# A two-layer hybrid backbone with a mixture of experts: the second place of the expert order gets 64 slots and is filled by rank, and the list of experts by rank is made earlier

### What does this kernel compute?

```
aff = sigmoid(tok @ w_router)                       # 16 experts
g_sel = best of 4 groups (sum of its two best biased scores)
e_idx = the two best experts in that group;  w_sel = their aff, normalized to sum 1
for each expert e and the tokens sent to it:
    hb = silu(xb @ w_gate[e]) * (xb @ w_up[e])      # 1024 x 1024 each
    y  = hb @ w_down[e]                             # 1024 x 1024
out[token] = sum over its two experts of w * y
```

### What was edited?

Place 1 becomes an N place in both layers: the strings of kinds are written anew with the same number of W and N (layer 0: W N WWN WWN WWN WWWNN, layer 1: WNWWN WWNWN WWNWNN). Only expert 0 is fixed; place 1 is filled by rank, like all others of its kind. So `place[1]` can be made only when the ranks and the slots are known: it moves behind the row numbers, and `slots_of` finds the slots of the expert that holds the place's rank. The list `of_rank` moves from `ranks` to right behind the rank; SP waits for it ahead of place 1's first load, where it waited ahead of place 2's before. GpSimd gathers place 1's rows in halves of 64. The numbers in the waits for `routed` are adjusted. TensorE's `place_first` is not changed.

```diff
@@
 FEW = 64
 TOKENS = 4 * P
 NOBODY = 1 << 20
-KINDS = ["WWN" * 4 + "WWNN", "WWNWN" * 2 + "WWNWNN"]
-FIXED = {0: 0, 1: 1}
+KINDS = ["WN" + "WWN" * 3 + "WWWNN", "WNWWN" + "WWNWN" + "WWNWNN"]
+FIXED = {0: 0}
 W_OFF = {"q": 0, "kv": 512, "f": 768, "v": 1280, "x1": 1792, "x2": 2304, "ga": 2816, "gf": 3840, "gh": 4864}
 ROWS_PER_PART = 64
@@
                     if e not in stands:
                         if len(stands) == len(FIXED):
-                            sp.wait_ge(routed, 4 * l + 3)
+                            sp.wait_ge(routed, 4 * l + 1)
                         r = rank_at(l, e)
                         stands[e] = sp.value_load(of_rank[0:1, r:r + 1], min_val=0, max_val=NE - 1)
                     return stands[e]
@@
                 for b in range(2):
                     pool.wait_ge(h2_stored[b], 16 * (T_BEFORE[l] + len(T)) // 2)
                 pool.wait_ge(second_idx, l + 1)
-                pool.indirect_dma_start(xs[:, 1, :], None, h2_of[l][:, :],
-                                        bass.IndirectOffsetOnAxis(ap=idx_over[:, 0:1], axis=0)).then_inc(xs_loaded[1], 16)
-                pool.wait_ge(routed, 4 * l + 2)
+                h2_halves = h2_of[l].rearrange("t (h n) -> (t h) n", h=2)
+                if wide(l, 1):
+                    pool.indirect_dma_start(xs[:, 1, :], None, h2_of[l][:, :],
+                                            bass.IndirectOffsetOnAxis(ap=idx_over[:, 0:1], axis=0)).then_inc(xs_loaded[1], 16)
+                else:
+                    pool.indirect_dma_start(xs[:, 1, 0:CH], None, h2_halves,
+                                            bass.IndirectOffsetOnAxis(ap=idx_over[:, 0:1], axis=0)).then_inc(xs_loaded[1], 16)
+                pool.wait_ge(routed, 4 * l + 3)
                 for tb in T:
                     for i2 in range(2):
                         pool.indirect_dma_start(row_tok_of[l][:, :], bass.IndirectOffsetOnAxis(ap=idx_tok[:, i2, tb:tb + 1], axis=0),
@@
                 nc.gpsimd.tensor_scalar(idx_few[:, :, :], idx_few[:, :, :], 2.0, upper, ALU.mult, ALU.add).then_inc(halved, 1)
                 pool.wait_ge(halved, l + 1)
                 pool.wait_ge(weighed, 2 * l + 2)
-                h2_halves = h2_of[l].rearrange("t (h n) -> (t h) n", h=2)
                 ys_halves = ys_dram.rearrange("t (h n) -> (t h) n", h=2)
                 last_row = len(T) * P - 1
                 for e in range(2, NE + 2 if l + 1 < DEPTH else NE + 1):
@@
                 b = take(("cnt", l))
                 nc.vector.tensor_copy(r(11), b[:, 0:w16]).then_inc(dve_took, 1)
                 dve.wait_ge(dve_took, took[0])
-                for e in range(2):
-                    link(nc.vector.scalar_tensor_tensor(out=rt1[:, 5 + e, 0:nt], in0=r16(11)[:, :, e], scalar=1.0,
-                                                        in1=r16(9)[:, :, e], op0=ALU.add, op1=ALU.mult))
-                    TT(place[e][:, 0:nt, :], slot_no.unsqueeze(1).broadcast_to([P, nt, P]),
-                       rt1[:, 5 + e, 0:nt].unsqueeze(2).broadcast_to([P, nt, P]), ALU.is_equal).then_inc(placed, 1)
+                link(nc.vector.scalar_tensor_tensor(out=rt1[:, 5, 0:nt], in0=r16(11)[:, :, 0], scalar=1.0,
+                                                    in1=r16(9)[:, :, 0], op0=ALU.add, op1=ALU.mult))
+                TT(place[0][:, 0:nt, :], slot_no.unsqueeze(1).broadcast_to([P, nt, P]),
+                   rt1[:, 5, 0:nt].unsqueeze(2).broadcast_to([P, nt, P]), ALU.is_equal).then_inc(placed, 1)
                 b = take(("tot", l))
                 rows_in = rt4[:, 0, 0:NE]
@@
                                                     in1=const[:, K_ORD:K_END], op0=ALU.mult, op1=ALU.add))
                 link(TT(wins, along(key), across(key), ALU.is_gt))
                 link(nc.vector.tensor_reduce(rank, wins, AX.X, ALU.add))
+                link(TT(wins, along(rank), across(iota), ALU.is_equal))
+                link(TT(wins, wins, along(iota), ALU.mult))
+                link(nc.vector.tensor_reduce(held, wins, AX.X, ALU.add))
+                nc.vector.tensor_copy(of_rank[:, :], held).then_inc(routed, 1)
                 if "N" in KINDS[l]:
                     link(nc.vector.tensor_scalar(few, rank, KINDS[l].count("W") - 0.5, float(P - FEW), ALU.is_gt, ALU.mult))
                     link(nc.vector.scalar_tensor_tensor(out=r16(13), in0=r16(11), scalar=FEW - 0.5,
@@
                     nc.vector.tensor_scalar(idx_tok[:, i2, 0:nt], rt1[:, 2 + i2, 0:nt], -1.0, None, ALU.add)\
                         .then_inc(routed, 1)
+                def slots_of(e, at):
+
+                    link(nc.vector.tensor_scalar(held, rank, float(rank_at(l, e)), 1000.0, ALU.not_equal, ALU.mult))
+                    link(nc.vector.scalar_tensor_tensor(out=r(14), in0=r(11), scalar=1.0, in1=r(9), op0=ALU.add, op1=ALU.mult))
+                    link(TT(r16(14), r16(14), held.unsqueeze(1).broadcast_to([P, nt, NE]), ALU.add))
+                    link(nc.vector.tensor_reduce(rt1[:, at, 0:nt], r16(14), AX.X, ALU.min))
+
+                slots_of(1, 6)
+                width = P if wide(l, 1) else FEW
+                for at in range(0, P, width):
+                    t = TT(place[1][:, 0:nt, at:at + width], slot_no[:, 0:width].unsqueeze(1).broadcast_to([P, nt, width]),
+                           rt1[:, 6, 0:nt].unsqueeze(2).broadcast_to([P, nt, width]), ALU.is_equal)
+                    if at + width < P:
+                        link(t)
+                t.then_inc(placed, 1)
+
                 def ranks():
-                    link(TT(wins, along(rank), across(iota), ALU.is_equal))
-                    link(TT(wins, wins, along(iota), ALU.mult))
-                    link(nc.vector.tensor_reduce(held, wins, AX.X, ALU.add))
-                    nc.vector.tensor_copy(of_rank[:, :], held).then_inc(routed, 1)
                     if "N" in KINDS[l]:
                         link(TT(rows_in, rows_in, few, ALU.add))
                     nc.vector.tensor_reduce(most[:, :], rows_in, AX.X, ALU.max).then_inc(routed, 1)
@@
                 low(0, 1)
                 dve.wait_ge(second_mm, l + 1)
-                nc.vector.tensor_copy(idx_over[:, 0:1], bank[MOD_BANK][:, 0:1]).then_inc(second_idx, 1)
+                if wide(l, 1):
+                    nc.vector.tensor_copy(idx_over[:, 0:1], bank[MOD_BANK][:, 0:1]).then_inc(second_idx, 1)
+                else:
+                    nc.vector.tensor_scalar(idx_over[:, 0:1], bank[MOD_BANK][:, 0:1], 2.0, upper, ALU.mult, ALU.add)\
+                        .then_inc(second_idx, 1)
                 def shares():
@@
                     link(TT(r16(13), r16(12), rt1[:, 2, 0:nt].unsqueeze(2).broadcast_to([P, nt, NE]), ALU.is_equal))
                     yield
                     if l + 1 == DEPTH:
-                        link(nc.vector.tensor_scalar(held, rank, float(rank_at(l, NE - 1)), 1000.0, ALU.not_equal, ALU.mult))
-                        link(nc.vector.scalar_tensor_tensor(out=r(1), in0=r(11), scalar=1.0, in1=r(9), op0=ALU.add,
-                                                            op1=ALU.mult))
-                        link(TT(r16(1), r16(1), held.unsqueeze(1).broadcast_to([P, nt, NE]), ALU.add))
-                        link(nc.vector.tensor_reduce(rt1[:, 7, 0:nt], r16(1), AX.X, ALU.min))
-                        link(nc.vector.scalar_tensor_tensor(out=r(2), in0=r(1), scalar=P + 0.5, in1=r(10), op0=ALU.is_gt,
+                        slots_of(NE - 1, 7)
+                        link(nc.vector.scalar_tensor_tensor(out=r(2), in0=r(14), scalar=P + 0.5, in1=r(10), op0=ALU.is_gt,
                                                             op1=ALU.mult))
                         link(TT(r(3), r(10), r(2), ALU.subtract))
                         link(nc.vector.tensor_reduce(rt1[:, 6, 0:nt], r16(3), AX.X, ALU.add))
@@
                     if l + 1 == DEPTH:
                         pe.wait_ge(last_shared, nt if wide(l, NE - 1) else 2 * nt)
-                        pe.wait_ge(xt_lo, wide_before(l, 2))
+                        if wide(l, 1):
+                            pe.wait_ge(xt_lo, wide_before(l, 2))
+                        else:
+                            pe.wait_ge(xt_hi, banks_before(l, 2))
                         for k in range(nt):
                             ins = turn(bank[0][:, k * P:(k + 1) * P], last_share[:, k, :], 1)
                         ins.then_inc(last_mm, 1)
```

### What did one profiled run look like?

The page is one execution under the profiler, slowest core; times in us unless marked ns, Lnnn a source line. Parts: engine busy times, 40 slices in busy tenths (PEclk is TensorE's granted clock), DMA queues, the critical chain, the costliest instruction groups (busy, mean ns, idle before and its releaser), DMA issues.

```text
span 1919.1 us, 22542 instructions
## 1 busy us (share of the span) xinstructions
PE 1822.1 (95%) x8664; PEld 1301.7 (68%) x8664; DVE 1338.0 (70%) x1535; ACT 846.8 (44%) x939; POOL 225.6 (12%) x260
## 2 busy tenths in 40 slices
PE   6999999999999999999999898999999999989995
PEld 2788657787888676767674477578776666657651
DVE  4677579898779676767672688778786566657633
ACT  2323632222337555555552344534455355545521
POOL 2000110112014101010100200100120101010100
PEclk9999999999999999999999999999999999999998
DMA  9766525668379999999999877286699999999997
GB/s 356 262 239 225 160 97 156 233 234 296 116 281 345 421 420 415 421 417 410 412 410 407 341 258 261 74 272 232 220 376 368 420 420 400 422 409 400 407 419 288
DMA packets 130813, 610.27 MB, mean 318 GB/s; under 512 B 17059, under 2 KB 19311, under 8 KB 74512
## 3 DMA queue, kind: packets, MB, share of 16 engines
q1 hardware_dynamic: 101496, 503.62, 66.9%
q0 software_dynamic: 26256, 100.41, 14.8%
q10 hardware_dynamic: 2952, 4.77, 0.7%
HBM read 593.78 MB, written 27.59 MB: 324 GB/s over the span
## 4 chain that ended last, share of the span: by engine, by line
PE 67%; DMA 13%; DVE 13%; ACT 4%; issue 2%; SPq 1%; POOL 0%; ACTq 0%; DVEq 0%; POOLq 0%
PE bank L2647 56%; DMA ring<-in_w_exp_down_dram 8%; PE bank L3140 6%; DVE work L1773 4%; DMA work<-hp_dram 2%; PE bank L2667 2%; DVE ring L1773 2%; DVE w_lo L1773 2%; ACT w_hi L1628 2%; DMA ring<-in_w_mod_dram 1%; DVE m_lo L1773 1%; PE bank L2657 1%; PE bank L2930 1%; DMA work<-in_w_mod_dram 1%; DMA x<-in_ctx_dram 1%
## 5 line engine op out<-in xcount | busy, mean ns | idle before, releaser
L1773 DVE TENSOR_TENSOR w_lo<-ring,w_hi 128x2048 fp32r<-128x2048 f32 x228 | 519.5, 2290 | 197.7 <-ACT w_hi L1628 196.8
L1628 ACT ACTIVATE w_hi<-ring 128x2048 fp32r<-128x2048 f32 x228 | 435.7, 1918 | 180.4 <-PE bank L2647 125.2
L2647 PE MATMUL bank<-w_hi,xsT_hi 128*128 128x512 f32 x608 | 238.6, 392 | 11.2 <-DVE w_lo L1773 9.5
L1352 ACT ACTIVATE m_hi<-ring 128x1024 fp32r<-128x1024 f32 (+1 forms) x128 | 129.9, 1031 | 265.3 <-PE bank L2647 219.7
L2647 PE MATMUL bank<-w_lo,xsT_hi 128*128 128x512 f32 x608 | 236.9, 390 | 0.0
L1773 DVE TENSOR_TENSOR m_lo<-ring,m_hi 128x1024 fp32r<-128x1024 f32 (+1 forms) x128 | 148.9, 1188 | 58.2 <-ACT m_hi L1352 56.7
L2647 PE MATMUL bank<-w_hi,xsT_lo 128*128 128x512 f32 x608 | 187.4, 389 | 0.0
L2647 PE MATMUL bank<-m_lo,hT_hi 128*128 128x512 f32 (+1 forms) x496 | 187.2, 377 | 0.0
L3140 PE MATMUL bank<-ring,mixed 128*64 128x512 f32 x832 | 181.5, 594 | 0.2 <-DMA ring<-in_w_exp_up_dram 0.2
L2647 PE MATMUL bank<-m_hi,hT_hi 128*128 128x512 f32 (+1 forms) x448 | 171.1, 382 | 8.4 <-DVE m_lo L1773 6.6
L2647 PE MATMUL bank<-m_hi,hT_lo 128*128 128x512 f32 (+1 forms) x400 | 149.7, 374 | 0.0
(11 more groups left out here) (328 smaller groups left out, 2787.4 us busy)
## 6 DMA issues: line engine op xcount, KB each, us to landing
ring<-in_w_exp_gate_dram SPq DMA_DIRECT2D x128, 1024.0 KB, 12.4
ring<-in_w_exp_up_dram SPq DMA_DIRECT2D x128, 1024.0 KB, 12.9
ring<-in_w_exp_down_dram SPq DMA_DIRECT2D x128, 1024.0 KB, 12.3
ring<-in_w_in_dram SPq DMA_DIRECT2D x44, 1024.0 KB, 7.4
work<-in_w_mod_dram POOLq DMA_DIRECT2D x40, 1024.0 KB, 5.3
work<-hp_dram SPq DMA_DIRECT2D x54, 256.0 KB, 4.6
work<-mod_dram POOLq DMA_DIRECT2D x8, 1024.0 KB, 9.5
ring<-in_w_out_dram SPq DMA_DIRECT2D x8, 1024.0 KB, 5.3
```

The source lines that it names most:

```text
L1352: nc.scalar.activation(high_of(key, q)[:, 0:n], ring[:, cols], ACT.Copy).then_inc(split_hi, 1)
L1628: nc.scalar.activation(w_hi[:, n % N_HIGH, :], raw(slot_of(n)), ACT.Copy).then_inc(hi_done, 1)
L1773: return nc.vector.tensor_tensor(o, a, b, op)
L2647: return nc.tensor.matmul(o, a, b, start=first, stop=last)
```

### How long did it take before?

| | |
|---|---|
| time before, median of 3 runs | 1918.2 us (1914.2 to 1919.38) |
| the profiled execution: its time, its span | 1920.84 us, 1919.1 us |
| TensorE, VectorE, ScalarE, GpSimd busy | 95%, 70%, 44%, 12% of the span |
| moved by DMA | 610.27 MB, mean 318 GB/s |
| the weights of the experts | 384 loads of 1024 KB |

### What was expected?

The prediction took the DMA weight stream to bound the expert stages; +6.3 − 1.2 us in layer 0 and +4.7 − 6.6 in layer 1 gave +3.2 on 1918.2, said as 1921 us, range 1912 to 1928.

### What happened to the run time?

Run time stayed within half a per cent, up by 0.40%.

The changed kernel took 1923.47 us (median of 6 runs, 1921.82 to 1926.5) beside 1917.0 us for the kernel before (6 runs): ratio 1.0040, interval 1.0029 to 1.0051. In a second comparison on another chip the ratio was 1.0049 (1.0030 to 1.0067). It is slower: by 7.7 and 9.4 us by the ratios, by 6.5 and 10.1 us by the medians.

A forecast was written before the change was run, and what follows sets the result against it.

The forecast's parts named there:

- rival 1: Both expert stages: delay kept, only the DMA's idle share returns, +8.2 us, 1926 us; chance 0.30.
- no change: Whole kernel: time within 0.3%, 1912.4 to 1924.0 us; chance 0.53.
- Routing: VectorE and TensorE ahead of the expert stages: later second place delays the first expert 4.3 us (layer 0), 2.75 (layer 1).
- The clock: TensorE idle 4.2 us ahead of the token matmuls: clock falls to 1.2 GHz in both layers, 2.0 us each.
- What the order gives back, layer 1: 6.6 us: Layer 1's expert stage: DMA at 421 GB/s behind the earlier 64-slot expert, 43.2 us in place of 49.8.
- The 3.5 us that I held possible: Layer 1's expert stage: smaller gain if few quarters in flight let the DMA reach only 393 GB/s.
- The sum: Both layers: +5.1 us in layer 0 and −1.9 in layer 1, together +3.2 us.
- layer 0's 1.2 us: Layer 0's expert stage: time taken back by the earlier 64-slot expert, at most 5.6 us.
- neither part is absorbed later: Both layers: DMA full to each layer's end, so delay and gain both stay in the time.
- The ends of the stages: Both layers' DMA-bound ends: +5 us in layer 0 and, on its own, −2 us in layer 1.
- GpSimd: Layer 0, gather for the third place: about 2.7 us later, at 603.6 us, covered since TensorE needs it not before 617.

The follow-up runs named there:

- half first: Changed kernel with both halves of place 0's rows turned on TensorE before the wait for the second place; ratio 1.0010 to the kernel before.
- order alone: Kernel before with the new order of places, place 1 having 64 slots but keeping fixed expert 1; ratios 0.9982 and 0.9989 to the kernel before.
- place 0 first: Changed kernel with place 0's work moved ahead of the waits for the second place on TensorE and VectorE; ratio 1.0003 to the kernel before.
- 17 products: Changed kernel with 17 products without use on TensorE ahead of the wait for the second place; 1930.14 us, ratio 1.0077 to the kernel before.
- 8 products: Changed kernel with 8 products without use on TensorE ahead of the wait for the second place; 1926.83 us, ratio 1.0054 to the kernel before.
- old order: Changed kernel with the old order of 128-slot and 64-slot places, so the delay without the new order; 1924.56 us, ratio 1.0046 to the kernel before.
- list back: Changed kernel with the list of experts by rank made beside the first expert again, behind the row numbers; ratio 1.0042 to the kernel before.

### Why the prediction came out as it did

The measured 1923.47 us lies inside the range, midway between the forecast (1921) and rival 1 (1926). By the ratios, 1.0040 and 1.0049, it is rival 1 (8.2 us, 1.0043), not the forecast (3.2 us, 1.0017), and the likeliest class, no change, was not met: 1923.47 us lies under its end of 1924.0, but that counts from the three runs' 1918.2, and beside the kernel before it is 0.4% slower, outside 0.3%. So the number fell into the range because the range took in rival 1, and because two errors partly cancel: the order gave less than forecast, and the late starts cost less than they measure. Point by point:

- **Routing.** Right. What follows the second place on VectorE starts at 564.59 and 1403.53 us; on the clock of the kernel before that is 564.59 + 2.39 = 566.98 (forecast 567.1) and 1403.53 + 1.10 = 1404.63 (1404.75). The half stood behind it, as "half first" shows.
- **The clock.** Right. It fell in both pauses. Starts moved by 6.55 and 5.0 us (forecast 6.3 and 4.7), and with the clock kept up by 4.35 and 2.87, so the fall cost 2.2 and 2.1 us (taken 2.0); the rest of the delay is that of the sum, 4.3 and 2.75.
- **What the order gives back, layer 1: 6.6 us.** This step failed. It said that from the earlier 64-slot expert on "the DMA need not wait", and of what follows that "from there it is full". The stretch behind that expert did go at 420 GB/s, also in the changed kernel (421), so rival 1's reason, that a share of 0.96 is true occupation, is wrong too. But the low stretch came back two experts later, at 386 to 392 GB/s over 50 us, because the order moves the pair of 128-slot experts and doesn't remove it. By the stages of "order alone" layer 1 got 3.5 to 3.9 us back in place of 6.6. The 3.5 us that I held possible come near by chance: they were argued from the few quarters in flight, not from a second low stretch. I had compared the strings only up to their second place.
- **The sum.** The order alone gave 2.1 to 3.5 us in both layers together by the ratios, in place of 7.8; layer 0's 1.2 us was not too much (1.8 to 3.8 by the stages). Under the delay the time shows nothing of it that can be told. The delay without the new order cost 8.8 us (6.3 to 11.3) of its 11.9 us of later starts (6.9 and 4.9); so "neither part is absorbed later" is wrong as well, in the direction that helps. Nor is the stream full to each layer's end: in the kernel before, too, it moves only 393 GB/s from 350 to 400 us after layer 1's counts. The ends of the stages, forecast +5 and −2 us, came at +2.0 to +3.2 and +0.8 to +3.6.
- **GpSimd.** Covered in the changed kernel, as said: no matmul waited for place 2's rows. But the gather came 3.5 us earlier after the counts, not 2.7 later: its chain began 2.5 us later and then ran faster, with 13.6 us for the eight scatters (before 17.4) and 0.29 for the index arithmetic (2.84). That was luck, and the cover was thin: "place 0 first", with the first expert 6.4 us earlier and that chain later, lost 5.31 us there.

Not settled: how much of the order's gain survives under the delay (1.0046 without it, 1.0040 and 1.0049 with it, each uncertain by 0.001 to 0.002), where the 17 products lost 7 us, and the pause that came with the 8 products.

### What carries over to other kernels?

An engine's queue makes every instruction behind a wait as late as the thing waited for: before moving a producer later, list what is queued behind its wait and let whatever does not need it go first; here one wait moved on TensorE took back three quarters of the loss. When a new order of work is meant to close a gap in a stream, compare the whole order, since a gap that is moved earns little. Bytes landed by a fixed time after a common mark mostly repeat better from profile to profile (within 0.4 MB, about 1 us of stream) than the end of a stage of 500 us, and show what a delay costs the stream; but the mark has to lie behind the last stretch that the change moves. Of the order's 2.1 MB lead after 100 us in layer 1, 0.7 were left after 150.

### What did the hardware show that was not expected?

All six pauses of 3.74 to 4.08 us ahead of the token matmuls (changed, twice, and old order) were followed by the low clock. For shorter ones the length alone doesn't tell. A pause of 2.63 us left the clock up (list back, layer 0: 1.00 in it and behind it); in layer 1 of the same kernel one of 2.48 us did not. One of 2.05 us left it up in "place 0 first" and was followed by 0.51 in "half first", here in this order:

```profile
1401.04:1403.52 2.48, 0.00 (x0) 0.00 (x0) 2.17 (x13) 0.60 (x1) 0.00 (x0) 0.88 0.99 416
1403.52:1409.50 5.98, 5.98 (x24) 5.71 (x25) 3.55 (x4) 1.30 (x2) 2.24 (x3) 0.50 0.66 260
...
1398.59:1400.64 2.05, 0.00 (x1) 0.00 (x1) 1.81 (x11) 2.01 (x2) 0.00 (x0) 1.00 1.02 424
1400.64:1407.00 6.36, 6.36 (x30) 5.44 (x31) 5.93 (x7) 1.90 (x2) 2.03 (x1) 1.00 0.78 289
...
1401.89:1403.94 2.05, 0.00 (x0) 0.00 (x1) 1.81 (x11) 2.02 (x2) 0.00 (x0) 1.00 1.06 432
1405.00:1410.50 5.50, 4.72 (x12) 3.25 (x11) 4.87 (x7) 0.00 (x0) 3.12 (x2) 0.51 0.73 290
```

The trace of before has pauses of 2.60 us with either outcome too.

The same scatter of row numbers on GpSimd took 0.96 to 3.04 us in the changed kernel. In all fourteen profiles those that started 0.06 us or more into one of VectorE's weight subtractions (2.29 us) ended 0.83 to 0.91 us after it; those that started at most 0.04 us into one took 0.96 to 1.03. In the changed kernel the scatter of 574.43 ended at 577.47, the subtraction of 574.34 at 576.63. In "place 0 first", whose scatters lie beside these subtractions more often, the chain of eight took 17.1 us in place of 13.6 (17.4 in the kernel before). The Trainium skill, "GPSIMD Engine Reference", section 8 (Key points), says that GpSimd shares its on-chip memory interfaces with VectorE and contends with VectorE instructions that have two inputs there; the trace agrees with it, and no run here took the subtractions away.
